# Eight-core hybrid encoder block: projection banks, masks, norms and the place of cross attention rearranged

**Profile.** One profiled execution on the slowest core, in us unless ns is written; L12 is line 12 of the kernel. 1 busy time (PEld: TensorE's weight loads), 2 busy tenths in 40 slices (PEclk: granted clock), 3 DMA queues, 4 the chain that ended last, 5 costly groups with the idle time before them and its releaser, 6 DMA issues.

```text
span 4056.8 us, 64838 instructions; the slowest of 8 cores (4048.7 to 4056.8 us)
## 1 busy us (share of the span) xinstructions
PE 3853.5 (95%) x23860; PEld 1934.8 (48%) x23860; DVE 1852.5 (46%) x2687; ACT 1420.0 (35%) x2325; POOL 907.1 (22%) x984
## 2 busy tenths in 40 slices
PE   7999999988889999999989999998888899999998
PEld 3444466634545444444434444665344454444444
DVE  3121435658985444121442214366599854432214
ACT  4101234377775222101231012343777652221012
POOL 1100114335552111000110001233455610110000
PEclk9999999999999999999999999999999999999999
DMA  6432333622334333222433214125233343422212
GB/s 135 57 40 35 93 63 59 109 55 51 60 69 93 80 70 54 38 38 40 119 94 55 40 22 121 36 64 118 45 62 62 73 95 67 81 40 40 37 25 87
DMA packets 252883, 265.77 MB, mean 66 GB/s; under 512 B 161440, under 2 KB 179104, under 8 KB 250272
## 3 DMA queue, kind: packets, MB, share of 16 engines
q0 software_dynamic: 65088, 127.04, 21.7%
q1 hardware_dynamic: 187488, 134.58, 12.0%
HBM read 318.31 MB, written 57.67 MB: 93 GB/s over the span
## 4 chain that ended last, share of the span: by engine, by line
PE 88%; DVE 4%; ACT 3%; issue 2%; DMA 1%; SPq 0%; POOL 0%; DVEq 0%; ACTq 0%; POOLq 0%
PE ps L466 88%; DVE arena L466 4%; ACT arena L466 3%; DMA arena<-x 1%; SPq L466 0%; DMA scr_v<-arena 0%; DMA arena<-w1a 0%; ACT L466 0%; DMA scr_y<-arena 0%; POOL arena L466 0%; DVEq L465 0%; ACTq L465 0%; POOLq L483 0%; DVEq L483 0%; SPq L465 0%
## 5 line engine op out<-in xcount | busy, mean ns | idle before, releaser
L466 PE MATMUL ps<-arena 128*128 128x512 bf16 (+6 forms) x23860 | 3853.5, 322 | 193.1 <-DVE arena L466 102.7
L466 PEld LDWEIGHTS ps<-arena 128*128 128x128 bf16 x23860 | 1934.8, 99 | 2111.5 <-issue 351.4
L466 ACT ACTIVATE arena<-ps 128x512 bf16<-128x512 f32 (+6 forms) x1346 | 818.0, 640 | 1822.2 <-PE ps L466 1757.3
L466 DVE TENSOR_TENSOR arena<-ps,arena 128x512 f32<-128x512 f32 (+4 forms) x936 | 714.5, 776 | 1457.9 <-PE ps L466 1381.4
L466 POOL TENSOR_TENSOR arena<-arena 128x512 f32<-128x512 bf16 (+5 forms) x528 | 663.1, 1269 | 972.8 <-DVE arena L466 685.9
L466 DVE SCALAR_TENSOR_TENSOR arena<-ps,arena 128x512 f32<-128x512 f32 (+2 forms) x488 | 344.3, 712 | 452.7 <-PE ps L466 380.3
L466 DVE TENSOR_TENSOR arena<-arena 128x512 bf16<-128x512 bf16 (+5 forms) x556 | 456.6, 842 | 54.1 <-ACT arena L466 31.1
L466 ACT ACTIVATE arena<-arena 128x512 f32<-128x512 f32 (+6 forms) x590 | 351.0, 608 | 333.9 <-DVE arena L466 240.8
L466 ACT ACTIVATE arena<-ps,arena 128x512 f32<-128x512 f32 (+3 forms) x320 | 204.7, 657 | 377.2 <-PE ps L466 365.2
L466 DVE SCALAR_TENSOR_TENSOR arena<-arena 128x512 bf16<-128x512 f32 (+2 forms) x296 | 213.3, 788 | 73.0 <-ACT arena L466 58.8
L466 POOL DMA_DIRECT2D arena<-wst x120 | 67.4, 564 | 521.1 <-PE ps L466 519.4
(11 more groups left out here) (16 smaller groups left out, 32.3 us busy)
## 6 DMA issues: line engine op xcount, KB each, us to landing
arena<-wst POOLq DMA_DIRECT2D x120, 256.0 KB, 4.4
arena<-w1a POOLq DMA_DIRECT2D x88, 256.0 KB, 5.2
arena<-w2a POOLq DMA_DIRECT2D x88, 256.0 KB, 4.6
arena<-x SPq DMA_DIRECT2D x32, 512.0 KB, 6.4
scr_x<-arena SPq DMA_DIRECT2D x8, 2048.0 KB, 8.8
arena<-scr_x SPq DMA_DIRECT2D x32, 512.0 KB, 9.6
out<-arena SPq DMA_DIRECT2D x32, 512.0 KB, 3.5
scr_v<-arena SPq DMA_DIRECT2D x48, 256.0 KB, 4.0
```

The costliest lines, as they stand in the source:

```text
L466: ins = getattr(eng, rec.name)(**rec.kwargs)
```

**Starting point.**

| | before |
|---|---|
| time, median of 3 runs | 4058.96 us |
| profiled execution, its own time | 4058.42 us |
| span of its slowest core (core 3) | 4056.8 us |
| spans of the other cores | 4048.7 to 4054.8 us |
| mean granted TensorE clock, by core | 0.989 to 0.991 |
| PE (TensorE) busy | 3853.5 us, 95% |
| DVE (VectorE) busy | 1852.5 us, 46% |
| ACT (ScalarE) busy | 1420.0 us, 35% |
| POOL (GpSimd) busy | 907.1 us, 22% |
| chain that ended last | PE 88%, DVE 4%, ACT 3%, issue 2%, DMA 1% |

**Reference program.**

```python
# x (16, 2048, 1024); per sequence:
x = x + 0.5 * swiglu(rmsnorm(x, norm_ffn1), w_ffn1_in, w_ffn1_out)        # D_FF = 2816
h = rmsnorm(x, norm_mix)
aq, ak, av, mq, mk, mv, mo, mif, cq, gts = split(h @ w_in)
# A: 3 groups (window, dilation) = (128,1), (512,4), (2048,16), 8 slots of width 64 each
aq = rope(rmsnorm(aq, att_q_gain)) * 64**-0.5
ak = rope(rmsnorm(ak, att_k_gain))
y_att = dilated_attention(aq, ak, av)       # keys |i-j| <= 64 in each residue class mod r;
                                            # the groups of a slot merged by softmax denominators
# B: mLSTM, 4 heads of 128, forward and backward scans in chunks of 128
q, k = split(silu(centred_dwconv(concat(mq, mk), width=5)))
hm = mlstm(q, k, mv, gates) + flip(mlstm(flip(q), flip(k), flip(mv), gates))
y_ml = rmsnorm(hm) * gain * sigmoid(mo)
# C: cross attention, 4 heads of 128, into 256 memory tokens
ck, cv = split(rmsnorm(mem) @ w_mem_kv)
y_cx = softmax(rmsnorm(cq) * 128**-0.5 @ rmsnorm(ck).T) @ cv
g = sigmoid(gts + mix_gate_b)
x = x + (g0 * (y_att @ w_br_att) + g1 * (y_ml @ w_br_ml) + g2 * (y_cx @ w_br_cx)) @ w_out
x = x + 0.5 * swiglu(rmsnorm(x, norm_ffn2), w_ffn2_in, w_ffn2_out)
return rmsnorm(x, norm_final)
```

**Patch.**

- Norms over the 1024 features: the squares of two 128-feature slices are written in float32 by ACT, added by POOL into one bf16 tile, and each sum goes through the matmul with ones, four matmuls a block in place of eight.
- Attention: the outputs get one PSUM bank, and the projections of pairs 1 to 3 get three. For the dilation-4 group (`moff == 1024`, two of five units) the mask is an additive one, put into the bank by a matmul with the identity ahead of the scores; the other groups still multiply by a mask on DVE after the exponential.
- Cross attention: 8 of its 19 steps are interleaved with the last mLSTM head, after the memory preparation. Its small buffers are moved to bytes that hold the mLSTM's conv and V/O weights (`nzz`) and later V of head pair 0. To make room the mLSTM states `T` become a ring of 8, and a squares buffer goes. V of head pair 0 is loaded after the projections of pair 0 and cross attention.
- Between the sequences: `x` of the next sequence is loaded, and normed one block behind, in the last loop of the second feed-forward.
- Scheduler: in the feed-forwards a DMA may be issued at most 350 records ahead, in place of 1000.

```diff
         def rstd_of(tb):
             bk = nbank.next()
-            for kc in range(8):
+            for kp in range(4):
+                sa, sb = nsa.next(), nsa.next()
+                for kc, o in ((2 * kp, sa), (2 * kp + 1, sb)):
+                    S.act.activation(out=o, in_=xT[:, tb, kc, :], func=AF.Square)
                 sq = nsq.next()
-                xs_ = xT[:, tb, kc, :]
-                if kc % 4 == 3:
-                    S.pool.tensor_tensor(out=sq, in0=xs_, in1=xs_, op=ALU.mult)
-                else:
-                    S.act.activation(out=sq, in_=xs_, func=AF.Square)
-                S.pe.matmul(out=bank(bk), lhsT=ones_b, rhs=sq, start=(kc == 0), stop=(kc == 7))
...
+                S.pool.tensor_tensor(out=sq, in0=sa, in1=sb, op=ALU.add)
+                S.pe.matmul(out=bank(bk), lhsT=ones_b, rhs=sq, start=(kp == 0), stop=(kp == 3))
...
         def ffn(wa_d, wb_d, post_tb, first=False):
             m = A.top
+            S.look = 350
...
             A.top = m
+            S.look = 1000
...
         def cross_branch(b):
-            nw, nz = regions((RX[0], RX[0] + 20480)), regions((RX[0] + 25088, RX[0] + 55296))
+            nw, nz = regions((RR[0] + 59392, RR[0] + 83968)), regions((RX[0] + 25088, RX[0] + 55296))
...
-            SB2, OB2, PA, PS_ = Rot([0, 1]), Rot([2, 3]), Rot([4, 5]), Rot([6, 7])
+            SB2, OB2, PS_ = Rot([0, 1]), Rot([2]), Rot([6, 7])
...
+                PA = Rot([4, 5]) if p == 0 else Rot([4, 5, 3])
...
-                        if i == 0:
-                            load_v()
+                        if i == 0 and p > 0:
+                            load_v(p)
...
                     bk = SB2.next()
+                    add = moff == 1024
+                    if add:
+                        S.pe.matmul(out=bank(bk), lhsT=ident_b, rhs=amask[:, moff:moff + 512], start=True, stop=False,
+                                    skip_group_check=True)
                     for ka, qv, col, n, va, of in ents:
-                        S.pe.matmul(out=ps[:, bk, col:col + n], lhsT=ka, rhs=qv, start=True, stop=True)
+                        S.pe.matmul(out=ps[:, bk, col:col + n], lhsT=ka, rhs=qv, start=not add, stop=not add,
+                                    skip_group_check=add)
...
-                    S.dve.tensor_tensor(out=v(pt), in0=v(pt), in1=v(amask[:, moff:moff + 512]), op=ALU.mult)
+                    if not add:
+                        S.dve.tensor_tensor(out=v(pt), in0=v(pt), in1=v(amask[:, moff:moff + 512]), op=ALU.mult)
...
-            init(sets[0])
+            for g in range(3):
+                S.dve.memset(ap=sets[0][1][g][64:128, 0, :].bitcast(F32), constant=0.0)
+                S.dve.memset(ap=sets[0][1][g][0:64, 1, :].bitcast(F32), constant=0.0)
             interleave(proj_steps(0), cxs)
+            for g in range(3):
+                S.dve.memset(ap=sets[0][2][g][:, :, 64:128], constant=1.0)
+            load_v(0)
             init(sets[1])
...
-            nr = regions(RR, RN)
+            nr = regions((RR[0], RR[0] + 59392), (RR[0] + 83968, RR[1]), RN)
+            nzz = regions((RR[0] + 59392, RR[0] + 71680))
...
-            dgr = Rot([nr(BF16, [5, 128]) for _ in range(3)])
-            wmv = Rot([nr(BF16, [8, 256]) for _ in range(2)])
-            T = [nr(F32, [16, 130]) for _ in range(2)]
+            dgr = Rot([nzz(BF16, [5, 128]) for _ in range(3)])
+            wmv = Rot([nzz(BF16, [8, 256]) for _ in range(2)])
+            T = [nr(F32, [8, 130]) for _ in range(2)]
...
             for hd in range(4):
-                interleave(stage2(hd), stage1(hd + 1) if hd < 3 else prep)
-            return cxs
+                interleave(stage2(hd), stage1(hd + 1) if hd < 3 else prep + cxs[:8])
+            return cxs[8:]
...
-            if b:
-                S.bias = -300
-                for tb in range(4):
-                    load_x(b, tb)
-                for tb in range(4):
-                    norm_tb(V_NF1, tb)
-                S.bias = 0
...
+            def end_tb(tb):
+                final_tb(b, tb)
+                if b + 1 < nseq:
+                    load_x(b + 1, tb)
+                    for q in ([tb - 1] if tb < 3 else range(3 - 1, 4)):
+                        if q >= 0:
+                            norm_tb(V_NF1, q)
+
+            ffn(w2a_d, w2b_d, end_tb)
```

More of the change, by code:

```diff
@@ L59 @@
     __slots__ = ("eng", "name", "kwargs", "deps", "succ", "nd", "inc", "dma", "dsem", "dval", "seq", "cnt", "pre",
-                 "cost", "lat", "aset", "prio", "rt", "know", "pos", "start", "fin")
+                 "cost", "lat", "aset", "prio", "rt", "know", "pos", "start", "fin", "lk")
     def __init__(self, eng, name, kwargs, dma):
@@ L229, in _add @@
         rec.prio = rec.seq + self.bias
+        rec.lk = self.look
         self.recs.append(rec)
@@ L327, in schedule @@
                     t = ready[e][0]
-                    if t[2].dma and min(t[0], t[2].seq) > prog + self.look:
+                    if t[2].dma and min(t[0], t[2].seq) > prog + t[2].lk:
                         if late is None or t[0] < late[2]:
@@ L333, in schedule @@
                         s = max(s, future[e][0][0])
-                        if future[e][0][2].dma and min(future[e][0][2].prio, future[e][0][2].seq) > prog + self.look:
+                        if future[e][0][2].dma and min(future[e][0][2].prio, future[e][0][2].seq) > prog + future[e][0][2].lk:
                             continue
@@ L522 @@
 OFF_MIF, OFF_CQ, OFF_G = 6656, 6672, 7184
+NEGM = -30000.0
 V_NF1, V_NMIX, V_NF2, V_NFIN, V_NMEM = 0, 8, 16, 24, 32
@@ L565, in host_consts @@
     c["amask"] = np.ascontiguousarray(np.concatenate(
-        [M[:, 192:256], M[:, 64:256], M, M, M[:, 0:192], M[:, 0:64]] + g1c + g1c + m2, axis=1))
+        [M[:, 192:256], M[:, 64:256], M, M, M[:, 0:192], M[:, 0:64]] + [(g - 1.0) * 30000.0 for g in g1c + g1c] + m2, axis=1))
     inv = 10000.0 ** (-np.arange(0, 64, 2, dtype=np.float64) / 64.0)
@@ L756, in build @@
         noff = [ARENA_BYTES - NT]
-        nsq = Rot([A.view(noff[0] + i * 1024, BF16, [512]) for i in range(6)])
-        nr1 = Rot([A.view(noff[0] + 6144 + i * 2048, F32, [512]) for i in range(2)])
-        nrs = Rot([A.view(noff[0] + 10240 + i * 2048, F32, [512]) for i in range(2)])
+        nsq = Rot([A.view(noff[0] + i * 1024, BF16, [512]) for i in range(3)])
+        nrs = Rot([A.view(noff[0] + 3072 + i * 2048, F32, [512]) for i in range(2)])
+        nsa = Rot([A.view(noff[0] + 7168 + i * 2048, F32, [512]) for i in range(4)])
         A.cap = noff[0]
@@ L796, in rstd_of @@
             bk = nbank.next()
-            for kc in range(8):
+            for kp in range(4):
+                sa, sb = nsa.next(), nsa.next()
+                for kc, o in ((2 * kp, sa), (2 * kp + 1, sb)):
+                    S.act.activation(out=o, in_=xT[:, tb, kc, :], func=AF.Square)
                 sq = nsq.next()
-                xs_ = xT[:, tb, kc, :]
-                if kc % 4 == 3:
-                    S.pool.tensor_tensor(out=sq, in0=xs_, in1=xs_, op=ALU.mult)
-                else:
-                    S.act.activation(out=sq, in_=xs_, func=AF.Square)
-                S.pe.matmul(out=bank(bk), lhsT=ones_b, rhs=sq, start=(kc == 0), stop=(kc == 7))
-            r1, rstd = nr1.next(), nrs.next()
-            S.act.activation(out=r1, in_=bank(bk), func=AF.Ln, bias=EPS, scale=1.0 / D)
-            S.act.activation(out=rstd, in_=r1, func=AF.Exp, scale=-0.5)
+                S.pool.tensor_tensor(out=sq, in0=sa, in1=sb, op=ALU.add)
+                S.pe.matmul(out=bank(bk), lhsT=ones_b, rhs=sq, start=(kp == 0), stop=(kp == 3))
+            rstd = nrs.next()
+            S.act.activation(out=rstd, in_=bank(bk), func=AF.Ln, bias=EPS, scale=1.0 / D)
+            S.act.activation(out=rstd, in_=rstd, func=AF.Exp, scale=-0.5)
             return rstd
@@ L1138, in attention_branch @@
                 k_ = [new(BF16, [2, SEQ]) for _ in range(3)]
+                if s_ == 0:
+                    wrot = Rot([new(BF16, [8, 128]) for _ in range(3)])
+                    rope = new(F32, [2, SEQ])
                 v_ = [new(BF16, [16, 192]) for _ in range(3)]
@@ L1141, in attention_branch @@
                 if s_ == 0:
-                    wrot = Rot([new(BF16, [8, 128]) for _ in range(3)])
-                    rope = new(F32, [2, SEQ])
                     ptr = Rot([new(BF16, [512]) for _ in range(6)])
@@ L1163, in attention_branch, with load_v @@
             RG = (1, 4, 16)
-            SB2, OB2, PA, PS_ = Rot([0, 1]), Rot([2, 3]), Rot([4, 5]), Rot([6, 7])
+            SB2, OB2, PS_ = Rot([0, 1]), Rot([2]), Rot([6, 7])
             def by_class(ap2d, r):
                 return ap2d.rearrange("p (c i) -> p c i", c=r)
+            def load_v(p):
+                v_ = sets[p % 2][2]
+                for g in range(3):
+                    for s_ in range(2):
+                        S.dma(out=v_[g][:, :, 128 * s_:128 * s_ + 64], in_=vsp_d[g][:, 2 * p + s_, :, :])
             def proj_steps(p):
```

(15 more changed lines are left out.)

**Outcome.** The kernel now needs 2.7% less time.

| | before | after |
|---|---|---|
| undisturbed executions | 4052.85 to 4059.74 us | 3948.21 and 3949.09 us |
| profiled execution, its own time | 4058.42 us | 3949.09 us |
| span of its slowest core | 4056.8 us | 3947.6 us |
| mean granted TensorE clock, by core | 0.989 to 0.991 | 0.992 to 0.995 |

The changed kernel is faster: 0.9733 of the time before, with a 95% interval of 0.9704 to 0.9761, or about 108 us. The forecast was 3995 us, 64 us less than before, with a range of 3945 to 4045 us; 3949 us lies 4 us inside its lower edge, and outside the 2% that had been called most likely.

The account below looks back on a forecast made before the run. TensorE was taken to pace the kernel where the change acts, so idle time had to give the gain: 2 x (35 + 8) + 6 = 92 us, less 14 us a sequence, leaves 64 us: 3995 us, range 3945 to 4045 us.

Parts of the forecast that it names:

- That VectorE, once relieved of 64 mask products a sequence, lets TensorE idle less: Attention stretch: VectorE loses 53 us of 360 busy, falls to near 78%; a third projection bank lets projections run ahead.
- its 21 us a sequence: Attention stretch: net gain a sequence, 35 us of TensorE idle time less 14 us of mask matmuls.
- The gain in the core: Attention core: of about 53 us of TensorE idle in 400 us, 35 go, less 14 us of mask matmuls.
- The charge of 14 us a sequence for the single output bank and for V loaded late: Attention: loss of 14 us a sequence from late loading of pair 0's V and from having one output bank.
- The strongest way to slower: Attention outputs: 64 tiles each make TensorE wait up to 2.7 us, 170 us, ending at 4150 us; slower by over 2%: 0.04.
- Cross attention, 8 us a sequence: Beside pair 0's projections: moving eight cross steps to the last mLSTM head gives back 8 us a sequence.
- The norms, 27.5 us for 128 matmuls fewer: Norms: four matmuls fewer for each of 32 blocks save TensorE 27.5 us, cancelling the mask matmuls once.
- The seam, 6 us: Between the two sequences: the 11.6 us gap should shrink by 6 us.

**Why the forecast had the side right and the size wrong.**

The kernel went from 4059 to 3949 us, about 108 us and 0.9733 of its time (0.9704 to 0.9761). The forecast was 3995 us, a gain of 64 us.

**The main cause.** 60 of the 108 us come from two parts that work only together, 53 of them inside the attention core: the mask products of the dilation-4 group taken from VectorE to TensorE, and a third PSUM bank for the projections. With both put back the changed kernel took 4009.8 us; with the masks alone put back 4010.8 us; with the banks alone put back 4004.4 us; with neither put back 3949 us. From its first to its last matmul of 32 columns the core of a sequence took 326 to 328 us before, 326 to 327 us with both put back, 322 to 330 us with one of them put back, and 300 us in the changed kernel. The core has two limits of nearly the same height. VectorE is one: with the masks on it, it is busy 173 of 181 to 186 us over two head pairs. The other is the chain that holds a projection's bank until VectorE has normalised it (square, matmul, two ScalarE steps, product): with the masks on TensorE but two projection banks (and one output bank) the same stretch takes 181.3 us while VectorE is busy 140 us and TensorE 162. Either limit alone keeps the stretch at 180 to 186 us, and with both gone it is 164.2 us with TensorE busy for 96% of it.

**That VectorE, once relieved of 64 mask products a sequence, lets TensorE idle less.** Right, but half of it. The forecast took the third bank as a help to this. Had only the masks been moved, its 21 us a sequence would have been wrong: the masks alone, with two projection banks, are worth 5 to 9 us in all (4001.0 and 4004.4 us against 4009.8), which is hardly more than the measurement resolves. Its load of VectorE was also read too high: it took the 91 us of one window for the whole stretch, 360 us of 400, and expected 78% behind the change. Over the 400 us it was 323, 81% (stretch, length; busy us and instructions of PE, PEld, DVE, ACT, POOL; clock; DMA share; GB/s):

```profile
880.00:1280.00 400.00, 343.49 (x3045) 194.08 (x3046) 323.24 (x431) 301.39 (x545) 203.07 (x164) 0.97 0.35 68
```

**The gain in the core, 35 us of idle time a sequence less 14 us for the mask matmuls, 42 us in all.** It measured 60 us with those matmuls paid and with one output bank. The term was sized from idle time alone, 53 us a sequence, and part of TensorE's stalls seems to have stood in its busy time: of the 109 us of span that went, 42 us left TensorE's busy time (3853.5 to 3811.1 us) at an equal count of matmuls. The mean granted clock rose from 0.989 to 0.992 on the profiled cores, which is an estimated 12 us of it (3853.5 us times 0.003). A single matmul between two waits is shown for 0.38 us where in a full stream one takes 0.215; how much of the other 30 us that is was not counted.

**The charge of 14 us a sequence for the single output bank and for V loaded late.** With 28 us this is the largest single error of the sum. The bank's part of it was wrong: with one output bank and two projection banks the kernel took 4001.0 us, with two output banks 4004.4, so the second output bank had been worth nothing that could be resolved. The strongest way to slower, every output tile making TensorE wait 2.7 us (4150 us), didn't occur: over two head pairs of the changed kernel, 164.2 us, TensorE idles 6.5 us in all. The part of V is another matter. It wasn't put back by itself, but the trace shows a price near 12 us. The last K of pair 0 is copied into its padded form by a DMA, and TensorE waits for this copy at the beginning of the core, 5.4 us in the first sequence and 6.4 in the second; before there was no such wait. Around this copy, before (start, length; x is the count; SPq is the queue of SyncE issuing DMAs):

```profile
2939.82 1.06 DVE L466 TENSOR_TENSOR arena<-arena 128x512 bf16<-128x512 f32 x1
2940.97 1.09 SPq L466 DMA_DIRECT2D arena<-arena  x2
```

and changed (idle before in brackets):

```profile
2868.95 1.06 DVE L467 TENSOR_TENSOR arena<-arena 128x512 bf16<-128x512 f32 x1
2869.64 2.21 SPq L467 DMA_DIRECT2D scr_y<-arena  x1
2871.95 2.47 SPq L467 DMA_DIRECT2D arena<-scr_v  x2
2874.51 3.64 SPq L467 DMA_DIRECT2D arena<-arena  x2
...
2883.97 5.41 PE L467 MATMUL ps<-arena 128*128 128x32 bf16 x36 [6.43 <-DMA arena<-arena]
```

Before, the copy is issued as soon as K is complete and lands 3.2 us later. Now the loads of V of pair 0 (`scr_v`) and a store stand ahead of it in the same queue: it is issued 4.5 us after K is complete and lands 9.2 us after that, and then TensorE starts. An estimate: had it landed 3.2 us after K was complete as before, at 2873.3 us, TensorE, free from 2877.5 us on, would not have waited. With the cross steps put back beside pair 0 TensorE waits 5.7 us for VectorE at this place instead. What it would give to issue the copy ahead of the loads wasn't tried.

**Cross attention, 8 us a sequence, 16 in all.** The mechanism was right and the size was not: with all steps put back beside pair 0 the kernel took 3975.7 us, 27 us more than changed, in the stretches from the beginning of the last mLSTM head to the end of the core (14 and 12 us). The forecast counted only the idle time beside pair 0, where ACT is loaded. The last mLSTM head had room as well: TensorE's busy time rose from 92 to 98 us in the 100 us from its beginning. The 100 us that follow, before and changed:

```profile
797.00:897.00 100.00, 86.76 (x374) 37.69 (x373) 50.22 (x69) 69.20 (x130) 37.38 (x34) 0.95 0.38 82
```

```profile
801.00:901.00 100.00, 90.87 (x415) 42.43 (x413) 56.33 (x76) 72.34 (x136) 40.53 (x34) 0.98 0.33 74
```

There TensorE went from 87 to 91 us at an equal load of ACT (69 and 72): ACT's load was spread over two stretches that TensorE fills. Not all of that is the move: from the beginning of the last mLSTM head to the core a sequence took 243 to 244 us before, 231 to 234 with the cross steps put back, and 224 changed. About 23 us in all thus went with parts that nobody put back; the buffers of cross attention, the smaller state ring, the fills of the padded buffers and the loads of V moved there.

**The norms, 27.5 us for 128 matmuls fewer.** Right in sign, less in size: with the norms put back the kernel took 3967.6 us, 19 us more (22 by the ratios). Most of the rest went at the start, where the norm is the critical chain and now goes through a POOL addition: TensorE was busy 69.9 of the first 100 us, against 80.6 with the old norms in the changed kernel, and waited 23.4 us for POOL in them.

**The seam, 6 us.** This part wasn't run by itself. From the first store of the first sequence's output to the first spill of `x` in the second it was 482 us before, and 469 to 471 us in the changed kernel and in the one with the old norms: 11 us less, shared with the shorter DMA look-ahead. From the end of the first core to the last mLSTM head of the second sequence it was 16.6 us less, of which the norms, put back, took 6.

**The sum, forecast and measured.** Core 42 and 61 us, with the price of the output bank inside it; output bank and V minus 28, where the bank showed nothing and V about minus 12, which stands in the rest; cross attention 16 and 27; norms 28 and 19 to 22; seam 6, and the rest about 0. That is 64 and 108. The rest depends on how one measures: by the slowest core nothing is left over, while by the mean of all cores of the undisturbed runs the parts are 58, 24 and 17 us of 110, and 11 us are left for the seam, the moved buffers, the state ring and the look-ahead less V's wait. How they share that is open. Cross attention and the norms were each put back with all else in place, so a gain that they share with another part is counted twice. Few of the errors cancel: the core gave 19 us more than forecast, the charge for the bank and V took 16 to 28 us less, cross attention gave 11 us more, and only the norms gave 6 to 9 us less. That 3949 us still lies in the range is owed to its width of 50 us either way.

**What to carry to other kernels.**

Where a stretch is held by a full engine and by a dependent chain through few buffers at once, removing one of the two limits shows next to nothing (here at most 9 us) and tempts one to drop the part; try the two together (here 60 us) before judging either. A buffer that is held through a long chain over several engines can be worth more than one that a shorter chain frees: here the same bank gave 52 us to the projections and nothing to the outputs. A load that is moved late can stand ahead of an urgent copy in its queue. A reduction moved ahead of a matmul saves TensorE time where the norm is hidden, and costs latency where it isn't, here at the kernel's start.

**What the runs showed that was not expected.**

The mask product on VectorE has no fixed price. The timeline of one stretch of the attention core with two projection banks and one output bank, lines of VectorE and POOL (start, length):

```profile
2999.47 4.98 POOL L467 TENSOR_TENSOR arena<-arena 128x512 bf16<-128x512 f32 x3
...
3002.86 1.87 DVE L467 TENSOR_TENSOR arena<-arena 128x512 bf16<-128x512 bf16 x1
...
3004.65 1.97 POOL L467 TENSOR_TENSOR arena<-arena 128x512 bf16<-128x512 f32 x1 [0.20 <-POOL arena L467]
...
3007.46 0.41 DVE L467 TENSOR_TENSOR arena<-arena 128x512 bf16<-128x512 bf16 x1
...
3007.68 2.33 POOL L467 TENSOR_TENSOR arena<-arena 128x512 f32<-128x512 bf16 x2 [1.05 <-DVE arena L467]
```

The bf16 product of 512 columns took 1.87 us while POOL was at its own products, and 0.41 us where it began with POOL idle. Over the whole trace of the kernel before, the 93 of these 224 products that overlap no POOL product took 0.41 to 0.43 us, the 30 that lie wholly within POOL's products average 1.02 us, and the 101 that overlap in part 1.18 us, up to 3.02. The Trainium skill (SBUF — State Buffer, "Who interferes with whom") says that a VectorE instruction with two SBUF inputs contends with a GpSimd instruction that reads SBUF; the trace agrees, with 0.42 against 1.02 us. The VectorE steps that read a projection from PSUM stayed at 0.743 us in the kernel before and in the one with masks and banks put back. So of the 0.83 us that the forecast took as the price of a mask product about half went with POOL's products beside it.
